# The three later RMS norms of a two-layer streaming encoder on one core: another way to the row statistic, finer tiles at the front, and the lower parts on GpSimd

**Profiler page.** The page is one execution under the profiler, slowest core; times in us unless marked ns, Lnnn a source line. Parts: engine busy times, 40 slices in busy tenths (PEclk is TensorE's granted clock), DMA queues, the critical chain, the costliest instruction groups (busy, mean ns, idle before and its releaser), DMA issues.

```text
span 3388.4 us, 47836 instructions
## 1 busy us (share of the span) xinstructions
PE 3237.2 (96%) x20219; PEld 2958.6 (87%) x20219; DVE 2114.6 (62%) x1855; ACT 1260.9 (37%) x956; POOL 123.3 (4%) x124
## 2 busy tenths in 40 slices
PE   6899998889989999999999999769999999999999
PEld 3677776667979999999999999659999999999999
DVE  4488885567897777677777777794344444334443
ACT  3344444455453343334433443443222222222221
POOL 0000000000000000000000000010000000000000
PEclk9999999999999999999999999889999999999999
DMA  9777776877655655556555565544333333334331
GB/s 351 266 258 264 247 249 239 307 281 264 232 173 178 216 201 188 186 198 211 186 197 187 198 210 192 203 140 160 124 126 131 127 124 124 125 125 134 124 124 62
DMA packets 325817, 646.50 MB, mean 191 GB/s; under 512 B 10881, under 2 KB 13513, under 8 KB 325321
## 3 DMA queue, kind: packets, MB, share of 16 engines
q1 hardware_dynamic: 317144, 630.17, 54.9%
q10 hardware_dynamic: 8586, 15.09, 1.3%
HBM read 631.46 MB, written 14.74 MB: 191 GB/s over the span
## 4 chain that ended last, share of the span: by engine, by line
PE 86%; DVE 6%; DMA 4%; ACT 3%; issue 1%; SPq 0%; ACTq 0%; DVEq 0%
PE bank L1521 23%; PE bank L1523 22%; PE bank L1522 22%; PE bank L1605 3%; PE bank L1607 3%; PE bank L1606 3%; PE bank L1548 3%; DMA raw<-in_w_ada 2%; PE bank L1716 1%; DVE w_lo L962 1%; DMA raw<-in_cache_k 1%; PE bank L1533 1%; DVE w_mid L967 1%; DVE w_top L969 1%; PE bank L1744 0%
## 5 line engine op out<-in xcount | busy, mean ns | idle before, releaser
L962 DVE TENSOR_TENSOR w_lo<-raw,w_hi 128x2048 fp32r<-128x2048 f32 x323 | 738.3, 2289 | 884.1 <-ACT w_hi L570 884.0
L570 ACT ACTIVATE w_hi<-raw 128x2048 fp32r<-128x2048 f32 x323 | 616.4, 1915 | 1351.8 <-PE bank L1523 1149.3
L1521 PE MATMUL bank<-h_hi,w_hi 128*128 128x384 f32 x3136 | 1056.9, 337 | 29.9 <-DVE h_lo L1048 18.3
L1522 PE MATMUL bank<-h_lo,w_hi 128*128 128x384 f32 x3136 | 1050.4, 335 | 0.0
L1523 PE MATMUL bank<-h_hi,w_lo 128*128 128x384 f32 x3120 | 1044.9, 335 | 0.0
L1521 PEld LDWEIGHTS bank<-h_hi,w_hi 128*128 128x128 f32 x3136 | 590.6, 188 | 52.3 <-issue 38.7
L1522 PEld LDWEIGHTS bank<-h_lo,w_hi 128*128 128x128 f32 x3136 | 590.7, 188 | 0.0
L1523 PEld LDWEIGHTS bank<-h_hi,w_lo 128*128 128x128 f32 x3120 | 587.5, 188 | 0.0
L1521 PE MATMUL bank<-act_hi,w_hi 128*128 128x384 f32 x1408 | 472.8, 336 | 0.0
L1523 PE MATMUL bank<-act_hi,w_lo 128*128 128x384 f32 x1408 | 470.5, 334 | 0.0
L1522 PE MATMUL bank<-act_lo,w_hi 128*128 128x384 f32 x1408 | 470.4, 334 | 0.0
(11 more groups left out here) (230 smaller groups left out, 2430.1 us busy)
## 6 DMA issues: line engine op xcount, KB each, us to landing
raw<-in_w_ada SPq DMA_DIRECT2D x192, 1024.0 KB, 5.8
raw<-in_w_gate SPq DMA_DIRECT2D x88, 1024.0 KB, 5.1
raw<-in_w_up SPq DMA_DIRECT2D x88, 1024.0 KB, 5.1
raw<-in_w_down SPq DMA_DIRECT2D x88, 1024.0 KB, 5.1
raw<-in_w_qkv SPq DMA_DIRECT2D x40, 1024.0 KB, 5.1
raw<-in_cache_k SPq DMA_DIRECT2D x32, 1024.0 KB, 6.3
raw<-in_cache_v SPq DMA_DIRECT2D x32, 1024.0 KB, 7.5
raw<-in_w_o SPq DMA_DIRECT2D x15, 1024.0 KB, 5.1
```

What stands on the lines that cost most here:

```text
L570: act.activation(w_hi[:, s], raw[:, s], ACT.Copy).then_inc(hi_ready, 1)
L962: dve.tensor_tensor(w_lo[:, s], raw[:, s], w_hi[:, s].bitcast(f32), ALU.subtract).then_inc(lo_ready, 1)
L1521: pe.matmul(out, w, a, start=start, stop=False)
L1522: pe.matmul(out, w, al, start=False, stop=False)
```

**Old kernel.**

| | us |
|---|---|
| median of 3 runs | 3394.22 (3392.4 to 3395.36) |
| the profiled execution, its own time | 3390.14 |
| its span in the trace | 3388.4 |
| PE busy | 3237.2 (96%) |
| VectorE (DVE) busy | 2114.6 (62%) |
| ScalarE (ACT) busy | 1260.9 (37%) |
| GpSimd (POOL) busy | 123.3 (4%) |

**Task.**

```python
def rms_norm(x, g):
    xf = x.astype(jnp.float32)
    y = xf * lax.rsqrt(jnp.mean(xf * xf, axis=-1, keepdims=True) + EPS)
    return (y * g.astype(jnp.float32)).astype(x.dtype)

def trunk(x, c, k_cache, ...):
    for i in range(DEPTH):
        shift1, scale1, gate1, shift2, scale2, gate2 = ada_modulation(c, w_ada[i], b_ada[i])
        h = rms_norm(x, g_mix[i]) * (1.0 + scale1) + shift1
        ...
        x = x + gate1 * mix
        h = rms_norm(x, g_ffn[i]) * (1.0 + scale2) + shift2
        x = x + gate2 * swiglu(h, w_gate[i], w_up[i], w_down[i])
```

**Patch.** For norms 1, 2 and 3:

- The last two partial sums are added on VectorE as well, so one 128x384 sum is left. TensorE takes it as the weight matrix, 128 tokens at a time, against one column of ones: the result is a 128x3 column with tokens on partitions. Mean plus EPS, root and reciprocal are made on 128x3. VectorE makes three diagonal matrices from it, and TensorE multiplies ones with them, as in norm 0. The result stays in PSUM and is read there (`rs_rows`); norm 2 copies it to `rsb` after its first two tiles.
- For norm 1 a small square root stands ahead of `square_last` on ScalarE.
- The tiles are normalized as 1, 1, 1, 1 and then six pairs. VectorE takes `h_lo` of tiles 0 and 1 alone; GpSimd takes `h_lo` of tiles 2 to 15, one at a time (`split_norm`).
- TensorE waits for the lower parts tile by tile (`front_split`, `back_split`). The first chunk of each SwiGLU stands outside the loop.
- The places of the weight conversions move: for norm 1, VectorE converts sub 1 after tiles 4 and 5 have been scaled, not before `norm_root`; ScalarE converts sub 2 ahead of the first tile, and subs 3 and 4 after tiles 10 and 11.

```diff
+            def split_norm(n):
+
+                for m in range(2, KT):
+                    pool.wait_ge(hhi_ready, HH[n] + (m + 1 if m < 4 else 5 + (m - 4) // 2))
+                    pool.tensor_tensor(h_lo[:, m], nbuf[:, m // 4 % 2, m % 4], h_hi[:, m].bitcast(f32), ALU.subtract).then_inc(back_split, 1)
...
             def root(n):
                 act.wait_ge(var_ready, n)
-                act.activation(rsb[:], rsb[:], ACT.Sqrt).then_inc(std_ready, 1)
+                act.activation(row_sum[:, 0:TT], row_sum[:, 0:TT], ACT.Sqrt).then_inc(std_ready, 1)
 
             def norm_apply(n, W):
                 put = mixed if n == 1 else dense
-                for f in range(2):
-                    norm_tiles(n, 2 * f, 2, f + 1)
                 put(W, 2)
-                norm_tiles(n, 4, 4, 3)
+                for m in range(4):
+                    norm_tiles(n, m, 1, m + 1)
+                norm_tiles(n, 4, 2, 5)
+                norm_tiles(n, 6, 2, 6)
+                norm_tiles(n, 8, 2, 7)
+                norm_tiles(n, 10, 2, 8)
                 put(W, 3)
-                norm_tiles(n, 8, 4, 4)
                 put(W, 4)
-                norm_tiles(n, 12, 4, 5)
+                norm_tiles(n, 12, 2, 9)
+                norm_tiles(n, 14, 2, 10)
...
+            act.activation(row_sum[:, TT:TT + 1], ones[:, 0:1], ACT.Sqrt)
             square_last(1)
             root(1)
...
                 if g == 3:
-                    for f in range(2):
+                    for f, rest in ((0, early[:]), (1, sq4[:, 0])):
                         dve.wait_ge(sq_ready, 5 * (n - 1) + 4 + f)
-                        dve.tensor_tensor(sq4[:, 2 * f], sq4[:, 2 * f], sq4[:, 2 * f + 1], ALU.add).then_inc(quad_summed, 1)
+                        step.mark(dve.tensor_tensor(sq4[:, 2 * f], sq4[:, 2 * f], sq4[:, 2 * f + 1], ALU.add))
+                        own()
+                        dve.wait_ge(quad_summed, 5 * (n - 1) + 3 + f)
+                        dve.tensor_tensor(sq4[:, 2 * f], sq4[:, 2 * f], rest, ALU.add).then_inc(quad_summed, 1)
                     return
...
                 dve.wait_ge(sq_used, n)
-                dve.tensor_scalar(rsb[:], bank[:, STAT_BANK[n], 0:TOK], 1.0 / D, EPS, ALU.mult, ALU.add).then_inc(var_ready, 1)
+                dve.tensor_scalar(row_sum[:, 0:TT], bank[:, STAT_BANK[n], 0:TT], 1.0 / D, EPS, ALU.mult, ALU.add).then_inc(var_ready, 1)
                 dve.wait_ge(std_ready, n)
-                step.mark(dve.reciprocal(rsb[:], rsb[:]))
+                step.mark(dve.reciprocal(row_sum[:, 0:TT], row_sum[:, 0:TT]))
                 own()
+                for t in range(TT):
+                    dve.tensor_scalar(diag[:, t], ident[:], row_sum[:, t:t + 1], None, ALU.mult).then_inc(diag_ready, 1)
+                dve.wait_ge(rs_done, n + 1)
...
             def norm_apply(n, W):
-                norm_scale(n, 0, 2, 1)
-                norm_scale(n, 2, 2, 2)
-                norm_split(n, 0, 2, 1, half_ready)
-                norm_split(n, 2, 2, 2)
                 put = mixed if n == 1 else dense
+                norm_scale(n, 0, 1, 1)
+                norm_scale(n, 1, 1, 2)
+                norm_split(n, 0, 1, 1, front_split)
+                norm_scale(n, 2, 1, 3)
+                norm_split(n, 1, 1, 2, front_split)
+                norm_scale(n, 3, 1, 4)
+                norm_scale(n, 4, 2, 5)
+                if n == 1:
+                    mixed(W, 1)
+                norm_scale(n, 6, 2, 6)
                 if n == 1:
                     mod_in(ADA_O + 3, other_half(3))
-                norm_scale(n, 4, 4, 3)
-                dve.wait_ge(h_ready, HR[n] + 1)
-                norm_scale(n, 8, 4, 4)
-                norm_split(n, 4, 4, 3)
                 put(W, 2)
-                norm_split(n, 8, 4, 4)
+                dve.wait_ge(front_split, FRONT[n] + 2)
+                norm_scale(n, 8, 2, 7)
+                dve.wait_ge(back_split, BACK[n] + 2)
+                norm_scale(n, 10, 2, 8)
                 put(W, 3); put(W, 4)
-                dve.wait_ge(h_ready, HR[n] + 2)
-                norm_scale(n, 12, 4, 5)
-                norm_split(n, 12, 4, 5)
+                dve.wait_ge(back_split, BACK[n] + 4)
+                norm_scale(n, 12, 2, 9)
+                dve.wait_ge(back_split, BACK[n] + 6)
+                norm_scale(n, 14, 2, 10)
...
             norm_coef(1)
             square_sum(1, 3)
-            mixed(W_FFN0, 1)
             norm_root(1)
...
             mixer_input(0)
+            step.mark(dve.tensor_copy(rsb[:], rs_rows(2)))
             dense(W_FFN0 + 5 * (CHUNKS - 1), 23)
...
             def norm_stats(n):
-                out = bank[:, STAT_BANK[n], 0:TOK]
-                pe.wait_ge(quad_summed, 5 * n - 2)
-                pe.matmul(out, ones[:], early_sum(n)[:], start=True, stop=False)
-                pe.wait_ge(quad_summed, 5 * n - 1)
-                pe.matmul(out, ones[:], squares(n, 3)[:, 0], start=False, stop=False)
+                b = STAT_BANK[n]
                 pe.wait_ge(quad_summed, 5 * n)
-                pe.matmul(out, ones[:], squares(n, 3)[:, 2], start=False, stop=True).then_inc(sq_used, 1)
+                for t in range(TT):
+                    last = pe.matmul(bank[:, b, t:t + 1], squares(n, 3)[:, 2, t * P:(t + 1) * P], ones[:, 0:1], start=True, stop=True)
+                last.then_inc(sq_used, 1)
+                for t in range(TT):
+                    pe.wait_ge(diag_ready, TT * n + t + 1)
+                    last = pe.matmul(bank[:, b, (t + 1) * P:(t + 2) * P], ones[:], diag[:, t], start=True, stop=True)
+                last.then_inc(rs_done, 1)
...
-                    if k == 2 and second_half:
-                        pe.wait_ge(h_ready, second_half)
+                    if norm and k0 + k < 2:
+                        pe.wait_ge(front_split, FRONT[norm] + k + 1)
+                    elif norm:
+                        pe.wait_ge(back_split, BACK[norm] + k0 + k - 1)
```

More of the change, by code:

```diff
@@ L318, in squares, with rs_rows @@
             return sq_rows[:, 4 * g:4 * g + 4] if n == 3 else nbuf[:, g % 2 if n == 1 else 0]
+        def rs_rows(n):
+            return bank[:, STAT_BANK[n], P:P + TOK]
         def early_sum(n):
@@ L1035, in norm_scale @@
                 nb = nbuf[:, m0 // 4 % 2, m0 % 4:m0 % 4 + tiles]
-                dve.tensor_tensor(nb, x[:, m0:m0 + tiles, :], rsb[:].unsqueeze(1).to_broadcast([P, tiles, TOK]),
+                rs = rs_rows(n) if n else rsb[:]
+                dve.tensor_tensor(nb, x[:, m0:m0 + tiles, :], rs.unsqueeze(1).to_broadcast([P, tiles, TOK]),
                                   ALU.mult).then_inc(xr_ready, 1)
@@ L1453, in mixer_input @@
             def mixer_input(j):
+                rs = rsb if j else rs_rows(2)
                 own()
@@ L1461, in mixer_input @@
                     step.mark(dve.memset(ext[:, :, 0:STATE], 0.0))
-                step.mark(dve.tensor_tensor(u_p, xp, rsb[:, 0:PROMPT].unsqueeze(1).to_broadcast([P, 2, PROMPT]), ALU.mult))
-                rs_s = rsb[:, PROMPT:TOK].rearrange("p (b t) -> p b t", b=STREAMS).unsqueeze(1).to_broadcast([P, 2, STREAMS, STEP])
+                step.mark(dve.tensor_tensor(u_p, xp, rs[:, 0:PROMPT].unsqueeze(1).to_broadcast([P, 2, PROMPT]), ALU.mult))
+                rs_s = rs[:, PROMPT:TOK].rearrange("p (b t) -> p b t", b=STREAMS).unsqueeze(1).to_broadcast([P, 2, STREAMS, STEP])
                 dve.tensor_tensor(u_s, xs, rs_s, ALU.mult).then_inc(xr_ready, 1)
@@ L1560, in norm_stats, with to_features @@
             def norm_stats(n):
-                out = bank[:, STAT_BANK[n], 0:TOK]
-                pe.wait_ge(quad_summed, 5 * n - 2)
-                pe.matmul(out, ones[:], early_sum(n)[:], start=True, stop=False)
-                pe.wait_ge(quad_summed, 5 * n - 1)
-                pe.matmul(out, ones[:], squares(n, 3)[:, 0], start=False, stop=False)
-                pe.wait_ge(quad_summed, 5 * n)
-                pe.matmul(out, ones[:], squares(n, 3)[:, 2], start=False, stop=True).then_inc(sq_used, 1)
-            def to_features(W, n, b0, act_h, act_l, k0, start, stop, rows_of=None, second_half=None, rest=None):
+                b = STAT_BANK[n]
+                pe.wait_ge(quad_summed, 5 * n)
+                for t in range(TT):
[5 more added lines that the diff above has]
+                last.then_inc(rs_done, 1)
+            def to_features(W, n, b0, act_h, act_l, k0, start, stop, rows_of=None, norm=None, rest=None):
                 W, s = unit(W, n)
@@ L1863, in down_rest, with mixed_chunk @@
                     to_features(W, n + s, down_bank(s), act_hi, act_lo, 0, True, True, s - 1 if rows_between else None)
-            def mixed_chunk(W, c, a, r, hr):
+            def mixed_chunk(W, c, a, r, norm=None):
                 pe.wait_ge(residual_taken, r - 1)
                 for j in range(4):
[L1869 to L1872, removed]
                     n = (0, 1, 4, 5)[j]
```

(17 more changed lines are left out.)

11 lines of the change are left out of this document (7 added, 4 removed).

**Estimate beforehand.** PE is busy nearly throughout and loses time where it stops at the norms; in norm 1 VectorE's queue sets the pace. Norm 1 +6.0, norm 3 -3.0, norm 2 -0.8 give +2.2: 3396.4 us by the median, range 3388.5 to 3402.5.

**Effect.** The edit hardly moved the run time (+0.14%).

| | before | after |
|---|---|---|
| device time, median of 20 runs each | 3393.64 us | 3398.24 us |
| lowest to highest | 3388.18 to 3396.96 | 3394.62 to 3402.84 |
| the profiled execution, its span | 3390.14, 3388.4 | 3394.9, 3392.9 |

The ratio is 1.0014 (95% interval 1.0008 to 1.0020): 4.6 us slower by the medians, less than the 0.2% that the prediction set as its bound, and inside the range. The forecast of 2.2 us slower had the sign and half the size.

The account below looks back on a forecast made before the run.

Parts of the forecast that it names:

- Norm 3, forecast -3.0: Norm 3: shorter statistic -1.3 and first tiles taken singly -1.7, the rest costed at nothing.
- PE's product: Statistic in norm 3: 384 columns become 1, so 2.09 falls to 1.35, -0.74; bounds 2.09 and 0.67.
- Rival D: All three norms: the statistic is not shorter, 1.3 lost three times, +6.1, 3400.3 us; chance 0.10.
- Norm 1, forecast +6.0: Norm 1: VectorE's queue +2.6, GpSimd beside VectorE +3.0, clock +0.4.
- the queue: VectorE in norm 1, first scaling to sub 8's `w_lo`: -9.0 taken off, 11.6 put on, +2.6.
- The two waits: Norm 1: VectorE waits for ScalarE's part of subs 3 and 5, 3.1 each, 6.2 in all.
- the holding: Norm 1: GpSimd's pieces hold VectorE's instructions, +3.0, bounds 0 and 10.
- The second fall of the clock: Norm 1: PE's wait at sub 3's `w_top` can lower its clock again, +0.4, between 0 and 2.4.
- Rival B: Norm 1: VectorE stops being the bound, -6.4 there, in all -10.2, 3384.0 us; chance 0.08.
- Norm 2: -0.8: Norm 2, ahead of the slot-freeing conversion: statistic -1.3, copy to `rsb` 0.56 less overlap; at worst 0.
- Rival A: Norm 1: GpSimd costs VectorE nothing, norm 1 +3.0, sum -0.8, 3393.4 us; chance 0.20.
- rival C: Norm 1, first scaling to sub 3's `w_top`: GpSimd holds VectorE for all ten pieces, +9.2, 3403.4 us; chance 0.15.

Follow-up runs that it names:

- e1_early: Changed kernel, in norm 1 ScalarE makes upper parts of subs 3 to 5 earlier; last residual add to sub 8 took 60.94 us, 62.00 with the change.
- e5_groups: Changed kernel, but norm 1 in the groups and order of the kernel before; add to sub 8 55.68 us, whole 3390.97 against 3392.28 before, ratio 0.9993.
- e2_noload: Changed kernel without the small square root ahead of norm 1's squares; last residual add to sub 8 took 60.92 us, 62.00 with the change.
- e7_ten: Changed kernel's ten groups in norm 1, lower parts on VectorE, sub 1's conversion before the root, no small root, upper parts early; add to sub 8 57.73 us.
- e4_vector: Changed kernel with norm 1's lower parts back on VectorE, one tile at a time; add to sub 8 62.16 us against 62.00 with the change.
- e8_pool: Ten groups, sub 1's conversion before the root, no small root, early upper parts, but norm 1's lower parts on GpSimd; add to sub 8 58.13 us.
- e3_twice: Changed kernel with GpSimd making each lower part of norm 1 twice; add to sub 8 70.86 us, 62.00 with the change.
- e9_fill: Norm 1 in the old groups with new statistic, sub 5's conversion filling VectorE's wait; add to sub 8 53.47 us, 3388.67 against 3393.54 before, ratio 0.9980.

**Why the prediction was nearly right.**

**Norm 3, forecast -3.0, measured -2.8.** From the last residual add to the first scaling: 7.72 before, 6.82 after, -0.90 against -1.3. Its terms: sums +0.66 (+0.75), PE's product 2.09 to 1.60, both at half clock, -0.49 (-0.74: the 1.35 was too low; six one-column products with their loads took 1.44 by themselves), mean plus EPS -0.40 (-0.4), from there to the scaling 3.18 to 2.51, -0.67 (-0.9). First scaling to PE: -1.88 (-1.7). Rival D, a statistic that is no shorter, is refuted. GpSimd behind was costed at nothing; PE waited for it once there, 0.17, which falls into the rest.

**Norm 1, forecast +6.0, measured +6.1.** VectorE took 1006.88 - 958.80 = 48.08 from the first scaling to the end of sub 8's `w_lo`, now 1013.35 - 959.49 = 53.86: +5.8 against +2.6 for the queue and +3.0 for GpSimd. The two waits came to 5.55 (forecast 6.2), the holding to 3.45 up to sub 3 (3.0) and 0.9 behind it. The first scaling came 0.3 later, forecast 0. PE's wait for sub 3, "several us", was 7.69. The second fall of the clock came (0.50 in the window above), but VectorE still ended last, so the 0.4 for it was not paid. That 6.1 meets 6.0 so closely is in part luck: the holding was 1.3 above its term, the waits 0.65 below, and the late first scaling stands where the clock was costed. Rival B (VectorE stops being the bound) falls, as `w_lo` of sub 8 ended at 1013.35, not before 1000.5; its price was too large as well, since of the 4.7 of waits only 1.35, 0.82 and 1.19 lie in norm 1. "Wrong if PE waits on GpSimd" named 0.66 of a wait that decides nothing: PE's wait 11 us later takes it in.

By the rule of the Trainium skill (SBUF — State Buffer, section Who interferes with whom), that VectorE with two SBUF inputs and a GpSimd instruction that reads SBUF exclude each other for the whole instruction, the weight conversions had to be held too. The trace agrees: 2.98 here, 2.96 to 3.10 in `e1_early`, while x times the scale, which reads PSUM, kept its 0.94 or 0.95 throughout. Rival A (GpSimd costs nothing) falls; rival C (ten pieces held in full, +10) was too high: of VectorE's instructions up to sub 3 only five were held, 0.6 to 0.8 each, and the other pieces ran beside PSUM reads or in its waits.

**What failed: norm 2 and a stage that was not costed.** The step "Norm 2: -0.8" carried norm 3's gain of 1.3 over, and with it norm 3's old product of 2.09, which ran at half clock; it read PE's restart from one profile, 2172.80. There the old product was slow too (2.46), and the freeing conversion came 0.5 sooner with the change. In the second profile of the same code the product ran at full clock (1.09), and against that the conversion comes 0.8 later. Norm 2 took 17.58 and 16.19 before and 16.8 to 17.1 in all ten changed kernels: whether the new statistic gains there hangs on PE's clock in the old one. And +0.7 in the mixer and +0.3 in the rest were not in the sum at all. The rest's is open: PE's 0.17 for GpSimd lies in it, but `e5_groups` has the same 0.3 without such a wait. 6.1 - 2.8 + 0.7 + 0.3 = 4.3, beside the 4.6 of the medians.

**Cause.** Shown: norm 1 lost through its written order and its groups. Of 6.1, the small root is 1.1 (`e2_noload`), the waits for ScalarE 1.1 net (`e1_early`), both with sub 1's conversion 4.4 once VectorE has the lower parts (`e7_ten`), the groups 2.0 (`e5_groups`). On VectorE alone the order is all of it: sub 8's `w_lo` ends at 61.95 with the change, 62.00 in `e4_vector`, 55.78 in `e7_ten`, 55.62 in `e5_groups` (five groups, with their wait of 2.2), 55.82 before; the 2.0 of the groups are PE's, through a later sub 4 and its clock. GpSimd, which was to pay for the groups, paid nothing (`e4_vector`) and cost 2.3 of VectorE's time where that had no waits (`e8_pool`). Sub 1's conversion was not moved back alone, so its own share is not separated.

**What to carry to other kernels.**

Work moved from a bound VectorE to GpSimd did not pay here: beside VectorE's two-input SBUF work a piece of 1.0 us on GpSimd cost VectorE 0.6 to 0.8, more than the 0.5 that the piece took there. It cost nothing beside instructions that read PSUM or while VectorE waited; whether it pays where a queue has only those, no run shows. Where one queue sets the pace, starting its consumer sooner buys a longer wait in the middle, and that wait can cost the clock: fill the queue's own waits first, and cut finer only where nothing else stands in the queue, as in norm 3. A term that rests on a PE product behind a wait is taken from two profiles, with the granted clock beside it: one product of the same code took 2.46 and 1.09.

**What was not expected of the hardware.**

VectorE and GpSimd alternate: where both had work without a gap, each instruction waited out one of the other's (3.0 to 3.1 and 2.9 to 3.1 in `e3_twice`), and neither was kept out for longer. PE's clock fell after surprisingly little waiting: behind waits of 1.28 and 1.35 it averaged 0.66 over 5 us (`e5_groups`), behind 0.55 and 1.35 it stayed at 1.00 (`e9_fill`), and so it did behind 1.02 and 1.35 (the second profile of the kernel before).
